# VectorE alone subtracts the tail weights' low halves, in a ring of eleven places

**Profiler page.** The page is one execution under the profiler, slowest core; times in us unless marked ns, Lnnn a source line. Parts: engine busy times, 40 slices in busy tenths (PEclk is TensorE's granted clock), DMA queues, the critical chain, the costliest instruction groups (busy, mean ns, idle before and its releaser), DMA issues. The chain is left out here.

```text
span 1182.9 us, 13849 instructions; the slowest of 8 cores (1153.2 to 1182.9 us)
## 1 busy us (share of the span) xinstructions
PE 1108.9 (94%) x5166; PEld 914.5 (77%) x5166; DVE 812.8 (69%) x1050; ACT 493.8 (42%) x746; POOL 396.2 (33%) x267
## 2 busy tenths in 40 slices
PE   5899999999999999999999999999987699969887
PEld 5688888888888888877888878888876478757675
DVE  4787836676776664688887856400489874489997
ACT  4444423233323332333345443211065565557664
POOL 0100244555555544000001133640056434336663
PEclk8888888999999999999999999999998899999999
DMA  8720645656666553986456621320675100267892
GB/s 271 239 71 1 214 142 180 228 186 226 208 228 204 205 178 99 296 243 199 151 190 201 212 70 45 108 49 1 213 250 213 71 1 2 75 227 269 308 307 93
DMA packets 64305, 197.36 MB, mean 167 GB/s; under 512 B 6640, under 2 KB 7920, under 8 KB 57200
## 3 DMA queue, kind: packets, MB, share of 16 engines
q1 hardware_dynamic: 64240, 196.49, 50.5%
HBM read 173.14 MB, written 21.23 MB: 164 GB/s over the span
## 5 line engine op out<-in xcount | busy, mean ns | idle before, releaser
L2270 PE MATMUL ps<-r_main,r_z 128*128 128x512 f32 x616 | 249.7, 405 | 7.0 <-DVE r_main L1491 7.0
L2272 PE MATMUL ps<-r_main,r_z 128*128 128x512 f32 x616 | 249.6, 405 | 0.0
L2271 PE MATMUL ps<-r_main,r_z 128*128 128x512 f32 x616 | 249.4, 405 | 0.0
L1307 POOL TENSOR_TENSOR r_z<-f_main,r_z 128x512 fp32r<-128x512 f32 x103 | 146.2, 1419 | 243.7 <-ACT r_z L808 243.7
L1374 POOL TENSOR_TENSOR tile_float32r<-tile_float,tile_float32r 128x768 fp32r<-128x768 f32 x53 | 114.4, 2169 | 155.2 <-ACT tile_float32r L1088 154.7
L1936 DVE TENSOR_TENSOR tile_float32r<-tile_float,tile_float32r 128x1024 fp32r<-128x1024 f32 x106 | 156.6, 1531 | 8.2 <-ACT tile_float32r L1088 7.7
L808 ACT CAST r_z<-f_main 128x512 fp32r<-128x512 f32 x127 | 77.7, 620 | 184.5 <-PE ps L2272 142.3
L2270 PEld LDWEIGHTS ps<-r_main,r_z 128*128 128x128 f32 x616 | 122.2, 198 | 33.2 <-DVE r_main L1491 8.0
L2271 PEld LDWEIGHTS ps<-r_main,r_z 128*128 128x128 f32 x616 | 122.3, 199 | 25.2
L2272 PEld LDWEIGHTS ps<-r_main,r_z 128*128 128x128 f32 x616 | 122.3, 199 | 25.2
L1088 ACT CAST tile_float32r<-tile_float 128x1024 fp32r<-128x1024 f32 x106 | 104.5, 1048 | 48.7 <-PE ps L2464 23.7
(11 more groups left out here) (286 smaller groups left out, 1988.4 us busy)
## 6 DMA issues: line engine op xcount, KB each, us to landing
tile_float<-in_w_tail SPq DMA_DIRECT2D x53, 1024.0 KB, 6.7
f_main<-in_ada SPq DMA_DIRECT2D x56, 512.0 KB, 7.2
act_d<-f_main SPq DMA_DIRECT2D x77, 256.0 KB, 2.2
f_main<-act_d SPq DMA_DIRECT2D x35, 512.0 KB, 6.0
f_main<-in_wg SPq DMA_DIRECT2D x10, 1024.0 KB, 6.8
f_main<-in_wu SPq DMA_DIRECT2D x10, 1024.0 KB, 7.2
f_w<-in_wo SPq DMA_DIRECT2D x20, 512.0 KB, 4.7
f_r<-in_ada SPq DMA_DIRECT2D x16, 512.0 KB, 15.6
```

Source lines behind the costliest of these rows:

```text
L1307: pool.tensor_tensor(prod_lo_t[slot], source_of(g), prod_hi_t[slot].bitcast(F32), ALU.subtract).then_inc(s["wl"], 1)
L2270: pe.matmul(out, wh, hi, start=start, stop=False, skip_group_check=True)
L2271: pe.matmul(out, wh, lo, start=False, stop=False, skip_group_check=True)
L2272: return pe.matmul(out, wl, hi, start=False, stop=stop, skip_group_check=True)
```

**Old kernel.**

| | before |
|---|---|
| time, median of 3 (lowest to highest) | 1186.76 us (1184.79 to 1198.28) |
| profiled execution, its own time | 1184.7 us |
| its span on the slowest core | 1182.9 us |
| TensorE matmul busy | 1108.9 us, 94% |
| VectorE busy | 812.8 us, 69% |
| ScalarE busy | 493.8 us, 42% |
| GpSimd busy | 396.2 us, 33% |
| mean granted clock of that core | 0.954 |

**Reference program.**

```python
x = x + 0.5 * ga1 * swiglu(h1, w_gate1, w_up1, w_down1)
q_n, ..., q_f, k_f, v_f, f_logit, gm_nsa, gm_fox = split(h @ w_in)
merged = sigmoid(gm_nsa) * (o_nsa @ w_up_nsa) + sigmoid(gm_fox) * (o_fox @ w_up_fox)
x = x + ga2 * (merged @ w_o)
h = modulate(rms_norm(x, g_ffn2), sh3, sc3)
x = x + 0.5 * ga3 * ((silu(h @ w_gate2) * (h @ w_up2)) @ w_down2)
out = rms_norm(x, g_final)
```

**Modification.** GpSimd no longer takes part in the split of the tail's weights: VectorE subtracts both halves whole, and TensorE no longer waits for GpSimd's count. The ring's places are looked up in a table: blocks 0 to 17 use six places, as before; blocks 18, 19, 24, 25 and 30 each open a new place, in SBUF tiles whose former content has been used by then, so that up to eleven blocks are held. One small tile (`rstd_own`) moves, and the reload of the core's own x is queued behind block 19 in place of block 17.

```diff
@@ -185,21 +185,36 @@
 
 
 
-RING_AT = (0, 2, 4, 8, 10, 20)
-RING = len(RING_AT)
+RING_AT = (0, 2, 4, 8, 10, 20, 43, 32, 45, 28, 16)
+RING = 6
 EARLY = 3
 HIGH_AT = (6, 12, 13, 14, 15, 22, 23)
 RING_LATE = RING_AT.index(20)
-LOW_POOL = 3 * HALF // 2
 OWN_CHUNKS = 6
 UP_AT = 2 * OWN_CHUNKS
 OUT_AT = UP_AT + 4
 FFN_AT = OUT_AT + 4
+FREED = {OUT_AT + 2: 6, OUT_AT + 3: 7, FFN_AT + 4: 8, FFN_AT + 5: 9, FFN_AT + 10: 10}
 FFN_FULL = FF // HALF
 FFN_REST = FF - FFN_FULL * HALF
 FFN_CHUNKS = FFN_FULL + 1
 DOWN_AT2 = FFN_AT + 4 * FFN_FULL + 2
 TAIL_N = DOWN_AT2 + NF // 2
+
+
+def ring_places():
+
+    order, places = list(range(RING)), []
+    for i in range(TAIL_N):
+        place = FREED[i] if i in FREED else order.pop(0)
+        places.append(place)
+        order.append(place)
+    return places
+
+
+PLACE = ring_places()
+PLACE_LAST = [max((j for j in range(i) if PLACE[j] == PLACE[i]), default=None) for i in range(TAIL_N)]
+PLACE_TURN = [PLACE[:i + 1].count(PLACE[i]) for i in range(TAIL_N)]
 CHUNK_BANK = (6, 7, 3, 4, 6, 7)
 
 
@@ -437,7 +452,7 @@
         y_tok = f_tile(18)
         x2, x2_sq, h3_raw = (f_tile(a).rearrange("p (n t) -> p n t", n=NT) for a in (19, 24, 18))
         h3 = [by_features(a) for a in (25, 48)]
-        rstd_own = f_tile(32)[:, 0:P]
+        rstd_own = f_tile(47)[:, 0:P]
         act_tok = f_tile(34, 3)[:, 0:FF]
         act_t2 = [r_tile(a, 3)[:, 0:FF].rearrange("p (k t) -> p k t", k=NF) for a in (37, 40)]
         x3, x3_sq, out_t = (f_tile(a).rearrange("p (n t) -> p n t", n=NT) for a in (26, 27, 30))
@@ -478,11 +493,11 @@
 
         p_ = {n: sem(f"p_{n}") for n in (
             "own_spilled", "k_in", "k_hi", "k_lo", "k_mm", "k_turned", "k_copied", "turn", "v_in", "v_hi", "v_lo", "v_fox_mm", "v_mm", "v_copied", "v_taken",
-            "own_moved", "tail_used", "w_high", "w_low", "w_low_pool", "g_hi", "g_lo", "w1_in", "pair", "blocks", "hid_mm", "hid", "cmp_mm", "cmp_out", "gates_mm", "own_taken", "q_mm", "q_turned", "q_copied", "q_low", "q_split", "q_high", "scaled", "st_high", "st_low",
+            "own_moved", "tail_used", "w_high", "w_low", "g_hi", "g_lo", "w1_in", "pair", "blocks", "hid_mm", "hid", "cmp_mm", "cmp_out", "gates_mm", "own_taken", "q_mm", "q_turned", "q_copied", "q_low", "q_split", "q_high", "scaled", "st_high", "st_low",
             "zeroed", "fl", "fl_exp", "f_mm", "cf", "mask", "fox_rows", "own_in",
             "scores", "max", "exp", "tr", "ev_act", "ev_dve", "pv", "sum", "o_act", "o_dve", "merge", "m_mm", "m_act", "m_dve",
             "y_act", "y_dve", "y_mm", "x2", "sq", "sq_mm", "std", "rstd", "h3u", "h3_hi", "h3", "silu", "act", "a_mm", "a_act", "a_dve", "x3", "final")}
-        tail_in = [sem(f"tail_in{r}") for r in range(RING)]
+        tail_in = [sem(f"tail_in{r}") for r in range(RING)] + s_x[1:] + both["row0"]
         q_ = {n: sem(f"q_{n}") for n in ("const", "rope", "pos", "sin", "own")}
 
         POOL_SUMS = (1, 2, 3, 5)
@@ -710,9 +725,20 @@
 
             def tail_weights(i):
 
-                if i >= RING:
-                    sp.wait_ge(p_["tail_used"], i - RING + 1)
-                sp.dma_start(ring[i % RING], aps["w_tail"][i]).then_inc(tail_in[i % RING], 16)
+                place = PLACE[i]
+                if PLACE_LAST[i] is not None:
+                    sp.wait_ge(p_["tail_used"], PLACE_LAST[i] + 1)
+                elif place == 6:
+                    sp.wait_ge(p_["scores"], FOX_DONE)
+                elif place == 7:
+                    sp.wait_ge(p_["scores"], ATT_N)
+                elif place == 8:
+                    sp.wait_ge(p_["tail_used"], OUT_AT)
+                elif place == 9:
+                    sp.wait_ge(p_["merge"], 6)
+                elif place == 10:
+                    sp.wait_ge(p_["tail_used"], OUT_AT + 4)
+                sp.dma_start(ring[place], aps["w_tail"][i]).then_inc(tail_in[place], 16)
 
 
             sp.wait_ge(both["x"], X_DONE)
@@ -745,7 +771,7 @@
                     sp.wait_ge(p_["hid_mm"], 2)
                 tail_weights(i)
             for i in range(2 * OWN_CHUNKS, TAIL_N):
-                if i == 2 * OWN_CHUNKS + RING:
+                if i == OUT_AT + 4:
 
                     sp.wait_ge(p_["own_spilled"], 16)
                     sp.wait_ge(p_["tr"], ATT_N)
@@ -1082,10 +1108,10 @@
                 for half in parts:
                     n = 2 * i + half
                     if half == parts[0]:
-                        act.wait_ge(tail_in[i % RING], 16 * (i // RING + 1))
+                        act.wait_ge(tail_in[PLACE[i]], 16 * (PLACE_TURN[i] + (PLACE[i] >= RING)))
                     if n >= len(high):
                         act.wait_ge(p_["tail_used"], (n - len(high)) // 2 + 1)
-                    act.copy(high[n % len(high)], ring_raw[i % RING][half]).then_inc(p_["w_high"], 1)
+                    act.copy(high[n % len(high)], ring_raw[PLACE[i]][half]).then_inc(p_["w_high"], 1)
 
             for t in range(NT):
                 act.wait_ge(p_["v_fox_mm"], t + 1)
@@ -1366,14 +1392,6 @@
                                       pattern=[[0, 2], [-CMP_STRIDE, HD]], channel_multiplier=1))
             own(7, pool.tensor_copy(ident_b, ident_f[:]))
 
-            def weight_low_rest(i):
-
-                pool.wait_ge(p_["w_high"], 2 * i + 2)
-                raw, low, hi = ring_raw[i % RING][1], ring_low[i % RING][1], high[(2 * i + 1) % len(high)].bitcast(F32)
-                cols = slice(T - LOW_POOL, T)
-                pool.tensor_tensor(low[:, cols], raw[:, cols], hi[:, cols], ALU.subtract).then_inc(p_["w_low_pool"], 1)
-
-
             pool.wait_ge(p_["pair"], 64)
             own(8, pool.memset(fox_rows, 0.0))
             for b in range(3):
@@ -1385,17 +1403,14 @@
                 rows, others = STACK_ROWS[s]
                 cols = slice(0, stack_cols[s])
                 pool.wait_ge(p_["st_high"], s + 1)
-                pool.wait_ge(*((p_["st_low"], s) if s > 0 and s != 2 else (p_["w_low_pool"], 2 * OWN_CHUNKS + s)))
+                if s > 0:
+                    pool.wait_ge(p_["st_low"], s)
                 pool.tensor_tensor(key_stack[s % len(key_stack)][others, cols], stack_source[s][rows, cols], key_stack[s % len(key_stack)][rows, cols].bitcast(F32),
                                    ALU.subtract).then_inc(p_["st_low"], 1)
 
-            for i in range(2 * OWN_CHUNKS):
-                weight_low_rest(i)
             stack_low(0)
             stack_low(1)
             pool.wait_ge(p_["st_low"], 2)
-            weight_low_rest(UP_AT)
-            weight_low_rest(UP_AT + 1)
             def group_scaled(u):
 
                 kind, h = ATT[u]
@@ -1417,8 +1432,6 @@
                     stack_low(STACK_FOR[u + 3])
                     pool.wait_ge(p_["st_low"], STACK_FOR[u + 3] + 1)
             pool.wait_ge(p_["st_low"], len(STACKS))
-            for i in range(UP_AT + 2, TAIL_N):
-                weight_low_rest(i)
 
         @block.vector
         def _(dve):
@@ -1930,10 +1943,9 @@
             def weight_low(i, parts=(0, 1)):
 
                 for half in parts:
-                    cols = slice(0, T - half * LOW_POOL)
-                    raw, low, hi = ring_raw[i % RING][half], ring_low[i % RING][half], high[(2 * i + half) % len(high)].bitcast(F32)
+                    raw, low, hi = ring_raw[PLACE[i]][half], ring_low[PLACE[i]][half], high[(2 * i + half) % len(high)].bitcast(F32)
                     dve.wait_ge(p_["w_high"], 2 * i + half + 1)
-                    dve.tensor_tensor(low[:, cols], raw[:, cols], hi[:, cols], ALU.subtract).then_inc(p_["w_low"], 1)
+                    dve.tensor_tensor(low, raw, hi, ALU.subtract).then_inc(p_["w_low"], 1)
 
             def blocks(kv):
 
@@ -2451,10 +2463,9 @@
 
                 pe.wait_ge(p_["w_high"], 2 * i + 2)
                 pe.wait_ge(p_["w_low"], 2 * i + 2)
-                pe.wait_ge(p_["w_low_pool"], i + 1)
                 n, parts = blocks // 2, []
                 for half in range(2):
-                    parts.append([t.rearrange("p (k c) -> p k c", k=n) for t in (high[(2 * i + half) % len(high)], ring_low[i % RING][half])])
+                    parts.append([t.rearrange("p (k c) -> p k c", k=n) for t in (high[(2 * i + half) % len(high)], ring_low[PLACE[i]][half])])
                 return [[part[:, k] for part in parts[half]] for half in range(2) for k in range(n)]
 
             def rows3(out, rows, k, hi, lo, start, stop):
```

**Forecast.** VectorE, slowed by GpSimd's subtractions, was taken to set the tail wherever TensorE isn't full. Gains of 12 us (second SwiGLU block), about 4 (steps before it) and 5 (query and gate blocks), together 21, gave 1166 us, range 1156 to 1178.

**Effect.** Faster: a run takes 2.6% less time than it did.

| | before | after |
|---|---|---|
| time, median of 6 (lowest to highest) | 1185.78 us (1183.23 to 1198.28) | 1159.55 us (1150.57 to 1285.63) |
| ratio | | 0.9742, 95% interval 0.9700 to 0.9784 |
| profiled execution, its own time | 1184.7 us | 1150.57 us |
| its span on the slowest core | 1182.9 us | 1148.8 us |
| GpSimd busy | 396.2 us | 283.5 us |

The ratio leaves out executions in which TensorE's clock was disturbed on one die, 1285.63 us among them. The change makes the kernel 2.6% faster; 0.9742 of 1185.78 us is 1155.2 us.

A forecast was written before the change was run, and what follows sets the result against it.

The forecast's parts named there:

- the sum: Whole tail: 12 us from the second SwiGLU block, about 4 before it, 5 from query and gate blocks; together 21 us.
- term for the second SwiGLU block: Second SwiGLU block: TensorE becomes the limit; its idle 6.2 us per 50 makes 13 us over 106 us, 12 taken.
- VectorE bounds the tail: Tail from 852 us: VectorE sets it wherever TensorE isn't full, busy 49.56 of 50 us between 1100 and 1150 us.
- TensorE's pause of 1.75 us in each chunk: Each gate and up chunk: pause put down to ScalarE is thought to be VectorE's third block arriving late, and goes.
- A half block takes 1.2 us with GpSimd idle: VectorE's subtractions in the tail: six that took 11.07 us should take 6 x 1.2, about 7.2 us.
- The steps between attention and that block give 4 us: Between attention and second SwiGLU block: subtractions stand ahead of the norm in VectorE's order; gain about 4 us.
- The query and gate blocks give 5 us: Query and gate blocks: TensorE waited 10.6 us for a subtraction; 5 taken, as GpSimd still splits key stacks beside it.
- The deeper ring covers the difference between 346 and 360 GB/s: Tail's weight transfers: queue could give about 346 GB/s, quicker TensorE asks 360; the deeper ring should cover the difference.
- The way to the other side: Tail: GpSimd wasn't what slowed VectorE, tail stretches some 20 us to 1207 us; slower by over 1% given 0.05.

**Why the prediction had the cause right and the size too small.**

The main cause of the outcome is that GpSimd's subtractions had been slowing VectorE's, and VectorE set TensorE's pace in the tail. With VectorE alone and the ring left at six places, the tail on a core at full clock took 305.6 us, against 330.5 us before and 305.7 us with the whole change (that is the second profile of the changed kernel; the first, taken with the result, has 307.0 us). With the eleven places and GpSimd's part put back it took 330.6 us. With GpSimd making equal subtractions for nobody beside it, VectorE's half block grew from 1219 to 1991 ns and the tail to 350.8 us.

What failed is the sum. Its term for the second SwiGLU block, 12 us, was too small: the block gave 14.0 us. And it put the loss of granted clock, which the kernels before and after have at different times, at nothing: of the 10.8 us between the 1166 us forecast and the 1155.2 us that the ratio gives, 5.8 to 7.1 us are left for it, though no run shows that they are all its doing.

- **VectorE bounds the tail, and TensorE's pause of 1.75 us in each chunk is VectorE's, though put down to ScalarE.** Right. The casts did not change (1048 ns before and after) and the pause went; TensorE was then busy 55.40 of 55.80 us. The trace of before shows it too, for the block that TensorE takes up at 1114.42 us:

```profile
1109.24 2.03 POOL L1374 TENSOR_TENSOR tile_float32r<-tile_float,tile_float32r 128x768 fp32r<-128x768 f32 x1
...
1109.49 2.87 DVE L1936 TENSOR_TENSOR tile_float32r<-tile_float,tile_float32r 128x1024 fp32r<-128x1024 f32 x1
...
1112.21 1.83 POOL L1374 TENSOR_TENSOR tile_float32r<-tile_float,tile_float32r 128x768 fp32r<-128x768 f32 x1 [0.93 <-ACT tile_float32r L1088]
...
1112.28 2.03 DVE L1936 TENSOR_TENSOR tile_float32r<-tile_float,tile_float32r 128x256 fp32r<-128x256 f32 x1
```

  The block's second cast ended at 1108.50 us and GpSimd's part at 1111.27 us; VectorE's quarter ended at 1114.31 us, and TensorE went on 0.1 us later. (It is the second of the three blocks in VectorE's run of six subtractions; the prediction named the third.) In each of the last 31 blocks, all of the second SwiGLU block, VectorE's part ended at least 0.28 us after GpSimd's. In the five of all 53 where GpSimd's ended 1.7 us or more after VectorE's, TensorE was at other work without a pause. So GpSimd's own part being late was not what held it.
- **A half block takes 1.2 us with GpSimd idle.** Right: 1218 ns, and six in 6.89 us where 7.2 were forecast. In the run with GpSimd busy for nobody, 31 of the 63 half blocks behind 1031 us began while GpSimd rested and took 1.21 to 1.23 us; the other 32 began while a subtraction of GpSimd ran, took 2.25 to 2.88 us, and ended 1.08 to 1.09 us after it. GpSimd's that began while a half block ran ended 1.67 to 1.72 us after it. In the lines of before above, the half block ended 1.09 us after GpSimd's and the quarter 0.27 us after the next. So the one that begins second is held up until the first is done, and 1812 ns is a mean of short and long ones. The Trainium skill, "SBUF — State Buffer", section "Who interferes with whom", says that a VectorE instruction with two SBUF inputs contends with a GpSimd instruction that reads SBUF, and that the order of issue decides which of the two is blocked. The trace agrees, with the numbers just given.
- **The second SwiGLU block gives 12 us.** This term was too small: the block gave 14.0 us (102.6 to 88.6). It was worked out from TensorE's idle time, 6.2 us in 50. The idle time did go, from 11.2 to 0.5 us in the block. But TensorE's busy time fell too, from 91.41 to 88.14 us, for the same matrix multiplications (420 and 418 recorded). Records overlap: they last 0.39 us and start every 0.23 us, and the first behind a pause lasts 0.47 us, so each pause also stands as some tenths of busy time. Idle time alone undercounts what pauses cost.
- **The steps between attention and that block give 4 us.** Right: 4.1 us in one profile (52.9 to 48.8), 5.5 us in the other.
- **The query and gate blocks give 5 us.** Between what the two profiles show, once attention is counted with them: 3.9 us in the first and 6.7 us in the second. From the first subtraction to the first softmax exponential of a head the time fell by 7.2 and 8.6 us (74.5 to 67.3 and 65.9), but the attention behind it grew by 3.3 and 1.9 us. In the second profile the growth stands where VectorE subtracts blocks 12 and 13 between the first heads while GpSimd still splits key stacks: four subtractions took 6.79 us, where two halves and two quarters had taken 5.20 us. There VectorE got the larger share and kept the contention.
- **The deeper ring covers the difference between 346 and 360 GB/s.** Right, and small: with six places the casts waited 14.9 us for transfers, which cost the block 1.4 us.
- **The sum.** 21 us were forecast; 23.5 us came on core 0 in the first profile and 24.8 us in the second, and 25.5 us between slowest cores that had lost the same early clock. That makes 1161 to 1162 us, within the range of 1156 to 1178, as the median of 1159.55 us is. The ratio puts the time at 1155.2 us, 0.8 us below the range; its interval, 1150.2 to 1160.2 us, reaches into the range. Of the 10.8 us between this and 1166, 1.2 are the lower time of before and rounding, 2.5 to 3.8 the terms (2.0 of them the second SwiGLU block), and the 5.8 to 7.1 that remain have no term in the prediction. A difference in lost clock can be of that size. An early loss moved the start of the tail by 25.2 us; in the execution of 1150.57 us, the first profile, the loss fell late, in the second SwiGLU block, and the slowest core's tail was 317.3 us, 10.3 us longer than core 0's. Whether this part is chance or the change makes a late loss more likely stays open: it came in one of two profiles of the changed kernel.
- **The way to the other side, that GpSimd wasn't what slowed VectorE and the time would grow,** is refuted by the run with GpSimd busy for nobody: 1219 ns without its subtractions, 1991 ns with them.

**What to carry to other kernels.**

Giving part of a VectorE operation with two SBUF inputs to GpSimd can cost VectorE more than it saves: compare VectorE's duration in a stretch where GpSimd rests (1.24 us here) with that beside it (1.81 us) before sharing the work, and add the two shares of VectorE (1.81 + 1.33 us) against the whole done alone (2 x 1.15 us). Read the instructions one by one too, as a mean hides that some are untouched (1.21 us) and others wait for GpSimd's to end (2.75 us in the mean in the run with GpSimd busy for nobody). Take the help away only where GpSimd is then really idle; where it goes on with other work, as beside attention here, the larger share is simply longer (6.79 us where it was 5.20). A wait that a profile puts down to the engine that finished last before it, ScalarE here, is checked against the order in which the slower engine gets through its list, and a deeper ring is tried only once transfers and not compute are the later of the two.

**What the runs showed of the hardware that was not expected.**

A granted clock of 0.81, which is neither of TensorE's two levels, 1.2 and 2.4 GHz, came on four cores at once: on cores 0, 1, 4 and 5 in the profile before and on cores 2, 3, 6 and 7 in both profiles after, two of each die. Before, cores 0 and 4 have 0.81 and 0.83 from 100 to 200 us, 0.98 and 1.00 from 200 to 300 us and 1.00 from 300 to 400 us, with TensorE busy throughout (100 us of each 100). In the first profile after it came behind 1030 us and stood at 0.81 from 1040 to 1120 us:

```profile
1040.00:1120.00 80.00, 80.00 (x340) 67.49 (x340) 65.70 (x63) 54.63 (x63) 0.00 (x0) 0.81 0.83 282
```

```profile
1040.00:1120.00 80.00, 79.60 (x380) 65.22 (x379) 72.15 (x70) 61.90 (x71) 0.00 (x0) 1.00 0.82 284
```

The first line is core 2, the second core 0 of the same execution: 340 matrix multiplications against 380, and TensorE busy for 80.00 and 79.60 us of 80. So in this window the core at the lower clock is not the one with more idle time. The Trainium skill, "TensorE: Matmul & The Clock Gate", tells of a peak-current limiter that takes a whole die to 13/16 of the clock when three of its cores run dense matrix multiplications, and holds it while the load lasts. The level agrees (0.81), the rest does not here: all eight cores ran the same dense work, two cores of each die kept 1.00, and in the early stretch the level was left again under the same load.
